# Post-norms with the weight product ahead of the rms, a halved last row block, and a transposed down projection for 16 tokens

## The diff under test

`post` multiplies by the norm's weight first, into the accumulator or the scratch buffer, and then, with the reciprocal rms, adds the product to the residual in one instruction. In the last row block of tile 8 the squares, both passes and the store go by halves of 512 columns. The down projection of tile 0 takes the weights as the stationary operand and the activations as the moving one; its result stands transposed (channels on partitions, 8 x 16 columns), is accumulated like that, is transposed once at the end and goes through a DRAM buffer into the layout of the norm.

```diff
@@ -298,6 +298,7 @@
     slab_s = nc.dram_tensor("slab_s", [9, 128, 8, 512], BF16).ap()
     wug_s = nc.dram_tensor("wug_s", [32, 128, 2, 8, 128], BF16).ap()
     wdn_s = nc.dram_tensor("wdn_s", [4, 128, 8, 1024], BF16).ap()
+    fs_s = nc.dram_tensor("fs_s", [8, DEC, 128], F32).ap()
     rot_s = nc.dram_tensor("rot_s", [128, 33, 2, 64], F32).ap()
 
     def sb(name, shape, dt):
@@ -640,18 +641,37 @@
         else:
             op("dve", lambda e: e.tensor_copy(out=dst, in_=src), [("pT",)], [tl["hk"][s]], 0.7)
 
-    def post(src_ap, src_res, out_ap, out_res, st_tile, sk, nm, s, m, wb_tile, wb_key, sq_out, sq_res, xs_):
+    def post(src_ap, src_res, out_ap, out_res, st_tile, sk, nm, s, m, wb_tile, wb_key, sq_out, sq_res, xs_, part=None):
 
         c = 12 * nxt(sk, nm) if sk == "sm" else 6 * nxt(sk, nm)
         ssa = st_tile[:m, c:c + 1]; aa = st_tile[:m, c + 1:c + 2]; ra = st_tile[:m, c + 2:c + 3]
         RS = ("st" + sk[1], c)
-        op("act", lambda e: e.activation(out=sq_out[:m, 0:1024], in_=src_ap, func=AF.Square, accum_out=ssa), src_res + [RS], [RS] + sq_res, c_act(1024, 0, 1))
-        op("dve", lambda e: e.tensor_scalar(out=aa, in0=ssa, scalar1=1.0 / D, scalar2=EPS, op0=ALU.mult, op1=ALU.add), [RS], [RS], 0.16)
-        op("pool", lambda e: e.tensor_tensor(out=ra, in0=aa, in1=negh[:m, 0:1], op=ALU.pow), [RS, ("negh",)], [RS], 0.8)
-        op("dve", lambda e: e.scalar_tensor_tensor(out=out_ap, in0=src_ap, scalar=ra, in1=wb_tile[:m, :], op0=ALU.mult, op1=ALU.mult),
-           src_res + [RS, wb_key], out_res, 1.28)
-        en, co = ("pool", 2.6) if wide[0] and sk == "sm" and X_POOL else ("dve", 1.22)
-        op(en, lambda e: e.tensor_tensor(out=x_sb[:m, xs_, :], in0=x_sb[:m, xs_, :], in1=out_ap, op=ALU.add), out_res + [("x", xs_)], [("x", xs_)], co)
+        gw = lambda hs: op("dve", lambda e: e.tensor_tensor(out=out_ap[:, hs], in0=src_ap[:, hs], in1=wb_tile[:m, hs], op=ALU.mult),
+                           src_of(hs) + [wb_key], out_of(hs), 0.15 + 0.00106 * (hs.stop - hs.start))
+        gx = lambda hs: op("dve", lambda e: e.scalar_tensor_tensor(out=x_sb[:m, xs_, hs], in0=out_ap[:, hs], scalar=ra, in1=x_sb[:m, xs_, hs], op0=ALU.mult, op1=ALU.add),
+                           out_of(hs) + [RS, ("x", xs_)], [("x", xs_)] if part is None else [("xh", hs.start // 512)], 0.15 + 0.0011 * (hs.stop - hs.start))
+        src_of = lambda hs: src_res if hs.stop - hs.start == D else [src_res[hs.start // 512]]
+        out_of = lambda hs: out_res if hs.stop - hs.start == D else [out_res[hs.start // 512]]
+        sq = lambda hs, ss: op("act", lambda e: e.activation(out=sq_out[:m, hs], in_=src_ap[:, hs], func=AF.Square, accum_out=ss), src_of(hs) + [RS], [RS] + sq_res, c_act(hs.stop - hs.start, 0, 1))
+        whole, halves = slice(0, D), (slice(0, 512), slice(512, D))
+        if part is None:
+            sq(whole, ssa)
+            op("dve", lambda e: e.tensor_scalar(out=aa, in0=ssa, scalar1=1.0 / D, scalar2=EPS, op0=ALU.mult, op1=ALU.add), [RS], [RS], 0.16)
+            op("pool", lambda e: e.tensor_tensor(out=ra, in0=aa, in1=negh[:m, 0:1], op=ALU.pow), [RS, ("negh",)], [RS], 0.8)
+            gw(whole)
+            gx(whole)
+        else:
+            sa2 = st_tile[:m, c + 3:c + 4]; a2 = st_tile[:m, c + 4:c + 5]
+            sq(halves[0], ssa)
+            op("dve", lambda e: e.tensor_scalar(out=aa, in0=ssa, scalar1=1.0 / D, scalar2=EPS, op0=ALU.mult, op1=ALU.add), [RS], [RS], 0.16)
+            gw(halves[0])
+            sq(halves[1], sa2)
+            op("dve", lambda e: e.scalar_tensor_tensor(out=a2, in0=sa2, scalar=1.0 / D, in1=aa, op0=ALU.mult, op1=ALU.add), [RS], [RS], 0.16)
+            op("pool", lambda e: e.tensor_tensor(out=ra, in0=a2, in1=negh[:m, 0:1], op=ALU.pow), [RS, ("negh",)], [RS], 0.8)
+            gw(halves[1])
+            for q, hs in enumerate(halves):
+                gx(hs)
+                part(q, hs)
 
     def tr_to(src_of, rsrc, dst, wk, m):
         op("pe", [lambda e, h=h: e.transpose(out=pT[:, h * 128: h * 128 + m], in_=src_of(h), identity=ident[:m, :m]) for h in range(H)],
@@ -945,13 +965,42 @@
         op("act", lambda e: e.activation(out=glS, in_=accS, func=AF.Gelu_apprx_tanh), [A_], [G_], 0.3)
         op("dve", lambda e: e.tensor_tensor(out=act_s[:, 8 * g:8 * g + 8, :], in0=ga_b, in1=glS, op=ALU.mult), [RK, G_], [("act_s", q) for q in range(8 * g, 8 * g + 8)], 0.29)
 
+    faF = Pm.rearrange("p h c -> p (h c)").bitcast(F32)[:, 128:256]
+
+    def down_s(tl, cs_, g):
+
+        al = [tl["aslot"][c] for c in cs_]
+        start, last = tl["done"] == 0, tl["done"] + len(cs_) == 32
+        tl["done"] += len(cs_)
+        pd, RD = pf_bank()
+        n = len(cs_)
+        op("pe", [lambda e, q=q, j=j: e.matmul(pd[:, j * DEC:(j + 1) * DEC], lhsT=wdn[:, cs_[q] % 8, j * 128:(j + 1) * 128], rhs=al[q][0],
+                                               start=(q == 0), stop=(q == n - 1)) for j in range(8) for q in range(n)],
+           [a[1] for a in al] + [("wdn", c % 8) for c in cs_], [RD], 8 * n * 0.029)
+        if start:
+            op("act", lambda e: e.activation(out=faF, in_=pd[:, 0:128], func=AF.Copy), [RD], [("faF",)], c_act(128))
+        else:
+            op("dve", lambda e: e.tensor_tensor(out=faF, in0=faF, in1=pd[:, 0:128], op=ALU.add), [RD, ("faF",)], [("faF",)], 0.29)
+        if last:
+            pt, RT = pf_bank()
+            tT = qf[:, 144:272]
+            op("pe", lambda e: e.transpose(out=pt[:, 0:128], in_=faF, identity=ident_f), [("faF",), ("ident_f",)], [RT], 0.4)
+            op("act", lambda e: e.activation(out=tT, in_=pt[:, 0:128], func=AF.Copy), [RT], [("fs", 1)], c_act(128))
+            dma(fs_s.rearrange("j t d -> (j t) d"), tT, [("fs", 1)], [("fs_s",)], ("fst",), 65536, lead=10.0)
+            RF = [("faccs", 0, 0), ("faccs", 0, 1)]
+            fa = facc_s[:DEC, 0, :]
+            dma(fa.rearrange("t (j d) -> t j d", j=8), fs_s.rearrange("j t d -> t j d"), [("fs_s",)], RF, ("fst2",), 65536, lead=10.0)
+            post(fa, RF, fa, RF, stat_f, "sf", 4, 0, DEC, wb_post_ffn, ("wb_post_ffn",), junk, [("junk",)], 8)
+            dma(ys, x_sb[:DEC, 8, :], [("x", 8)], [], ("y", 8), DEC * 4096)
+
     def down(tl, cs_, g):
 
+        if tl["t"] == 0:
+            return down_s(tl, cs_, g)
         fa, fk, al = tl["facc"], tl["fk"], [tl["aslot"][c] for c in cs_]
         start, last = tl["done"] == 0, tl["done"] + len(cs_) == 32
         tl["done"] += len(cs_)
-        if tl["t"]:
-            act_free.extend(a[1][1] for a in al if a[1][1] < act_n[0])
+        act_free.extend(a[1][1] for a in al if a[1][1] < act_n[0])
         n = len(cs_)
         for s in range(tl["ns"]):
             m = tl["msz"][s]
@@ -969,7 +1018,11 @@
                        [RD, (fk, s, half)], [(fk, s, half)], 0.69)
             if last:
                 RF = [(fk, s, 0), (fk, s, 1)]
-                post(fa[:m, s, :], RF, fa[:m, s, :], RF, stat_f, "sf", 4, s, m, wb_post_ffn, ("wb_post_ffn",), junk, [("junk",)], tl["slots"][s])
+                end = tl["t"] == 8 and s == 3
+                part = lambda q, hs: dma(tl["ydst"][s][:, hs], x_sb[:m, tl["slots"][s], hs], [("xh", q)], [], ("y", 9 + q), m * 2048)
+                post(fa[:m, s, :], RF, fa[:m, s, :], RF, stat_f, "sf", 4, s, m, wb_post_ffn, ("wb_post_ffn",), junk, [("junk",)], tl["slots"][s], part if end else None)
+                if end:
+                    continue
                 dma(tl["ydst"][s], x_sb[:m, tl["slots"][s], :], [("x", tl["slots"][s])], [], ("y", tl["slots"][s]), m * 4096)
 
     def ffn(parts, stage_i):
@@ -1038,7 +1091,7 @@
     P.handover([("yc", 0), ("yc", 1), ("hc_sb", 0), ("hc_sb", 1)], [("rt", q) for q in range(4)])
     P.handover([("hb", 0), ("hb", 1)], [("rto",)])
     P.handover([("qrot", q, h) for q in range(2) for h in range(2)], [("fs", q) for q in range(4)])
-    P.handover([("Pm",)], [("pos_fp",), ("inv_f",)])
+    P.handover([("Pm",)], [("pos_fp",), ("inv_f",), ("faF",)])
     P.stage = "rot"
     posinv = Pm.rearrange("p h c -> p (h c)").bitcast(F32)
     op("dve", lambda e: e.tensor_copy(out=posinv[:, 0:33], in_=pos_fp0), [("pos_fp0",)], [("pos_fp",)], 0.2)
@@ -1064,7 +1117,7 @@
     P.handover([("rt", q) for q in range(4)], [("yc", 0), ("yc", 1), ("hc_sb", 0), ("hc_sb", 1)])
     P.handover([("rto",)], [("hb", 0), ("hb", 1)])
     P.handover([("fs", q) for q in range(4)], [("qrot", q, h) for q in range(2) for h in range(2)])
-    P.handover([("pos_fp",), ("inv_f",)], [("Pm",)])
+    P.handover([("pos_fp",), ("inv_f",), ("faF",)], [("Pm",)])
     for t in range(3, 9):
         mixer([tiles[t]], t - 2)
         ffn([(tiles[t], range(32))], t - 1)
```

## What the kernel has to compute

```python
# D_MODEL = 1024, D_FF = 4096, SEQ = 4096, DEC_SEQ = 16, EPS = 1e-6
def rms_norm(x, w):
    xf = x.astype(jnp.float32)
    var = jnp.mean(xf * xf, axis=-1, keepdims=True)
    return (xf * lax.rsqrt(var + EPS)).astype(x.dtype) * w
...
    x = x + rms_norm(jnp.concatenate([o, yc], axis=-1) @ w_out, post_mix_w)
    # ConvFFN channel mixer
    h2 = rms_norm(x, pre_ffn_w)
    u, c_ffn_new = causal_dwconv(h2 @ w_up, c_ffn, ffn_conv_w)
    f = (jax.nn.gelu(u, approximate=True) * (h2 @ w_gate)) @ w_down
    x = x + rms_norm(f, post_ffn_w)
```

## Baseline

| what | value |
|---|---|
| time, median of 3 runs | 2044.03 us (2037.8 to 2418.83) |
| the profiled execution's own time | 2035.24 us |
| its span, slowest core (core 4) | 2033.7 us |
| spans of the other cores | 2012.9 to 2032.8 us |
| TensorE busy | 1968.1 us (97% of the span) |
| VectorE busy | 1282.0 us (63%) |
| ScalarE busy | 976.9 us (48%) |
| GpSimd busy | 479.8 us (24%) |
| granted TensorE clock, core 4 | 0.994 |

### Profiler output for the unedited kernel

One profiled execution on the slowest core, in us unless ns is written; L12 is line 12 of the kernel. 1 busy time (PEld: TensorE's weight loads), 2 busy tenths in 40 slices (PEclk: granted clock), 3 DMA queues, 4 the chain that ended last, 5 costly groups with the idle time before them and its releaser, 6 DMA issues.

```text
span 2033.7 us, 29432 instructions; the slowest of 8 cores (2012.9 to 2033.7 us)
## 1 busy us (share of the span) xinstructions
PE 1968.1 (97%) x10630; PEld 932.1 (46%) x10630; DVE 1282.0 (63%) x2317; ACT 976.9 (48%) x1929; POOL 479.8 (24%) x1031
## 2 busy tenths in 40 slices
PE   6998999999999999999999999999999999999997
PEld 3454444444544444444444444444444444444443
DVE  6677756668568655674656836668356755567445
ACT  6576784753444453444533444434534445334323
POOL 4654100102332421113211223104221132111001
PEclk9999999999999999999999999999999999999999
DMA  9946878976445544463435643446443544435332
GB/s 283 263 145 189 272 230 262 280 258 243 168 166 193 206 145 165 156 199 140 165 134 176 207 151 114 173 149 227 141 163 130 195 175 139 157 131 191 135 134 107
DMA packets 109522, 368.97 MB, mean 181 GB/s; under 512 B 8904, under 2 KB 43552, under 8 KB 97216
## 3 DMA queue, kind: packets, MB, share of 16 engines
q1 hardware_dynamic: 109104, 366.98, 53.2%
q10 hardware_dynamic: 272, 0.10, 0.0%
HBM read 313.43 MB, written 53.62 MB: 180 GB/s over the span
## 4 chain that ended last, share of the span: by engine, by line
PE 83%; DMA 8%; DVE 3%; ACT 3%; issue 1%; SPq 1%; POOL 0%; POOLq 0%; DVEq 0%; ACTq 0%
PE pF L903 33%; PE pF L962 20%; PE pM L713 9%; PE pM L752 7%; PE pM L851 5%; DMA wug<-wug_s 2%; DMA x_sb<-xp 2%; DMA wug<-w_in 2%; PE pM L903 1%; PE pT L634 1%; PE pM L962 1%; PE pF L713 1%; DMA v_sb<-w_down 1%; PE pT L657 1%; PE pF L752 1%
## 5 line engine op out<-in xcount | busy, mean ns | idle before, releaser
L903 PE MATMUL pF<-hT,wug 128*128 128x512 bf16 x3840 | 864.0, 381 | 16.2 <-DMA wug<-wug_s 7.1
L903 PEld LDWEIGHTS pF<-hT,wug 128*128 128x128 bf16 x3840 | 371.4, 98 | 455.5 <-DVE act L914 8.6
L962 PE MATMUL pF<-wdn,act 128*128 128x512 bf16 x1840 | 419.2, 379 | 7.4 <-DVE act L914 5.5
L906 ACT ACTIVATE up_sb<-pF 128x512 f32<-128x512 f32 x240 | 142.6, 594 | 347.0 <-PE pF L903 343.3
L962 PEld LDWEIGHTS pF<-wdn,act 128*128 128x128 bf16 x1840 | 177.9, 98 | 221.1 <-issue 7.3
L909 DVE SCALAR_TENSOR_TENSOR acc<-up_sb,cvec,acc 128x512 f32<-128x512 f32 x256 | 191.1, 747 | 134.6 <-ACT acc L908 134.4
L914 DVE TENSOR_TENSOR act<-pF,gl 128x512 bf16<-128x512 f32 x229 | 157.7, 689 | 139.5 <-ACT gl L913 124.3
L907 POOL COPY halo_f<-up_sb 128x2 f32<-128x2 f32 x256 | 70.2, 274 | 652.5 <-ACT up_sb L906 651.9
L913 ACT ACTIVATE gl<-acc 128x512 bf16<-128x512 f32 x256 | 159.8, 625 | 103.3 <-DVE acc L911 102.8
L713 PE MATMUL pM<-slab,hT 128*128 128x512 bf16 x856 | 199.5, 382 | 4.6 <-ACT slab L581 3.8
L911 DVE SCALAR_TENSOR_TENSOR acc<-up_sb,cvec,acc 128x512 f32<-128x512 f32 x256 | 198.7, 776 | 5.2
(11 more groups left out here) (368 smaller groups left out, 2256.2 us busy)
## 6 DMA issues: line engine op xcount, KB each, us to landing
wug<-wug_s SPq DMA_DIRECT2D x208, 512.0 KB, 3.9
wdn<-wdn_s SPq DMA_DIRECT2D x28, 2048.0 KB, 8.0
slab<-slab_s SPq DMA_DIRECT2D x54, 1024.0 KB, 5.4
x_sb<-xp SPq DMA_DIRECT2D x32, 512.0 KB, 8.0
stg<-w_up SPq DMA_DIRECT2D x32, 512.0 KB, 10.1
wug_s<-wug SPq DMA_DIRECT2D x32, 512.0 KB, 9.5
yp<-x_sb SPq DMA_DIRECT2D x32, 512.0 KB, 9.3
stg<-w_in SPq DMA_DIRECT2D x18, 512.0 KB, 10.0
```

Of the source, the lines that this page charges most:

```text
L903: op("pe", [lambda e, k=k, u=u, pp=pp: e.matmul(pp[:, :nt], lhsT=wug[:, sl, u, k, :], rhs=hT[:, k, :nt], start=(k == 0), stop=(k == 7)) fo ...
L906: op("act", lambda e: e.activation(out=upv[:, 2:2 + nt], in_=PU[:, :nt], func=AF.Copy), [RU, RUP], [RUP], c_act(nt))
L962: op("pe", [lambda e, q=q, hs=hs, m=m, cols=cols, pd=pd: e.matmul(pd[:m, :], lhsT=al[q][0][:, cols], rhs=wdn[:, cs_[q] % 8, hs], start=(q ...
```

## Timing with the edit

New time over old: 0.9902, so faster.

The kernel after takes 2019.72 us (median of 4 runs) where before it took 2041.97 us in the runs beside it. The ratio is 0.9902, with a 95% interval of 0.9888 to 0.9917: 20 us less, 17 to 23 us by the interval. Some executions ran at a disturbed clock, here one of after (2079.49 us) and one of before (2418.83 us), and all ratios of this document leave them out.

The account below looks back on a forecast made before the run. TensorE, busy 97% of the span, was taken as the bound, with VectorE setting the time only at the very end. Savings of 6 us (projection) and 4 us (end) from about 2040 gave 2030 us, range 2020 to 2041.

Parts of the forecast that it names:

- the projection: 16 tokens' down projection: 256 matmuls at 34 ns, 8.6 us, replace 64 taking 14.6 us, saving 6 us of TensorE.
- the end: After the last matmul: earlier last accumulation, shorter chain behind it and halved last store together save 4 us.
- the norms in the middle: Norms before the end: one pass shorter behind the power, but TensorE hardly waits for them, so no gain counted.
- 2 us sooner: At the end: weight product done while TensorE still runs, so the last accumulation ends about 2 us sooner.
- The chain after the accumulation: At the end: half square, power chain and two half passes take some 3 us instead of 4.6, saving 1.6 us.
- the halved store: At the very end: the last store is cut in half, which may give another 0.5 us.
- The way to the other side: Sample's DRAM trip holds the next tile's rotary buffer; TensorE's queue waits two trips of up to 9.3 us: near 2049 us.

## Afterwards

### Why the prediction got the direction and one term right, and half of the gain wrong

**The main cause.** The gain of 20 us hangs on the new order in the closing norms of the feed-forward part: the product with the norm's weight ahead of the rms. With only these norms put back to the old order (and the last row block whole, which alone made 2 us, no more than the noise) the kernel lost the whole gain: ratio to before 1.0002 (0.9986 to 1.0017), where the full change has 0.9902 (0.9888 to 0.9917). Putting the old projection back lost 7 us (ratio 0.9938), putting the old mixer norms back lost 5 us (0.9928), both with intervals that overlap that of the full change at their edges. These losses add up to more than 20 us, so the parts don't simply add: the runs fit the reading that TensorE's saved time is only worth something while the norms' chains keep up with it. The feed-forward norms were not timed without the two other parts.

**What was forecast.** 2030 us from about 2040, in three terms: 6 us from the projection, 4 us at the end, and nothing for the norms in the middle. Measured were 2019.72 us where the runs of before beside it had 2041.97, a gain of 20 us, and just under the range's lower end of 2020.

**The projection: forecast 6 us, right.** The price came from the same tokens' up and gate products, 34 ns for a matmul with 16 moving columns. The new ones took 28 ns each: 256 of them 7.1 us, against 14.6 us for the 64 wide ones, 7.5 us less. With the new norms in place the time shows about as much (0.9938 against 0.9902, 7 us). The Trainium skill, page "TensorE: Matmul & The Clock Gate", section "Back-to-back issue gap", gives an issue floor of about 25 ns for 1 to 64 moving columns; the trace's 28 ns lie near it. But the forecast took it for granted that TensorE time saved in a busy stretch is time saved, and alone it wasn't: with the projection as the only change the kernel took 2044.45 us, ratio 1.0022 (1.0011 to 1.0034). Near 640 us TensorE then waited 2.0 us for a pre-norm on VectorE and 1.6 us for a gelu that had waited for VectorE, and ran its next 16 matmuls at the half clock, 6.57 us instead of 3.62.

**The end: forecast 4 us, measured 2.7.** The time from the last gated product to the end of the span fell from 27.1 to 24.4 us. The mechanism named was right: the last accumulation stood in VectorE's queue behind passes that waited for the power, and with the weight product done during the power it ends 3 us sooner. Counted from the start of the last 64 matmuls, it ended after 18.05 us before (2024.80 + 0.68 - 2007.43) and after 15.03 us in the kernel with the last block whole (2006.72 + 0.68 - 1992.37, its core 2). The forecast said 2 us sooner, so this term was too small. Two sizes behind it were too large. The chain after the accumulation was to shrink by 1.6 us; it shrank by 0.3 us with the block whole, 8.2 to 7.9 us, because the power on GpSimd takes 1.46 us beside the wide weight product, which reads two SBUF operands, and 0.55 us when VectorE is free, and the new order puts that product right beside it. And the halved store was to give 0.5 us; the halves as a whole cost 0.6 to 0.7 us (24.4 us against 23.7 with the block whole), as the second half's square waits for the first half's mean, which stands behind a 1.28 us pass on VectorE. That the sum came out at 2.7 with 4 forecast is in part luck: the errors have different signs.

**The step that failed: "TensorE hardly waits for them, and I give them nothing".** This was said of the norms in the middle. TensorE was 97% busy, and no closing norm stood high among what it waited for. But the norm's price is paid elsewhere. At a tile boundary, VectorE has the old tile's closing passes and the new tile's chunks in one queue. At the boundary of tiles 4 and 5 the last closing pass ended 10.3 us behind the start of a run of 56 matmuls with the old order, and 6.8 us behind the start of the same run with the new. What the norm releases moves along: the stores, and with them the reload of the next tile's rows into the slots that they free. With the old order a store and a reload were issued at +0.6 and +1.0 us and the weights behind them landed at +15.9, with TensorE waiting for 1.6 us; with the new they were issued at -1.1 and -0.8, the weights landed at +14.8, and TensorE had the next mixer's transposes and first matmuls to run until +16.0. So the waits carried other names. On the slowest core, between 650 and 1950 us, waits for the up and gate weights were 6.6 us before and 0.5 us after; with only the feed-forward norms old they were 8.7 us. The median core shows it weaker, 2.9, 0.3 and 6.1 us, so these waits are a part of the gain and not all of it.

The stores' median landing, 9.3 us before and 4.4 after, is a tempting sign and a crude one. The landings form two groups, under 6 us and, for the most part, at 9 to 13, and what changed is that 14 stores instead of 20 are in the slow one (mean 7.8 and 6.8 us): at this boundary one store now goes out ahead of the 2 MB load of the down weights, and the two behind it still take 12.9 and 11.8 us. The transfers at the boundary are no fewer, and still crowded.

**The way to the other side.** It was said that the sample's trip through DRAM would hold the scratch buffer of the next tile's rotary for two landings of up to 9.3 us, and bring 2049 us. The 9.3 us were the median of the large stores' landings, not their longest (13.2 us on that core). The trip was shorter: its two transfers were issued at 490.4 and 498.3 us and landed after 7.9 and 4.7 us, 12.6 us in all. The next tile's first rotary did start late, at 510.56 us, right behind the sample's last pass on that buffer, but TensorE had 40 matmuls of the chunks to run meanwhile. What it did wait for was another thing, the longest wait of that stretch, 2.50 us at 510.7 us: the sample's two wide passes stand in VectorE's queue between a chunk's operations, and the gated product came late behind them. This cost is inside the gain that was measured. The larger stall came 130 us later, at the mixer norm near 640 us, and only without the new norms.

**What stays open.** The profiled executions differ by 15.3 us on the slowest core, the timed ones by 20 us. The runs of before that the ratios use spread from 2034.82 to 2044.03 us and its profiled one (2035.24) is among the quicker ones; how the remaining 5 us come about no trace shows. How much of each part's worth is the order that the list scheduler picked and how much is the shorter chain was not separated either, and this is the main rival left: with the norms alone new, the first stage took 2.9 us longer than before.

### What to carry to other kernels

Put the work of a norm that needs no rms beside the rms, also where the engine that waits seems never to wait for the norm: look at what the norm's last pass releases, the stores and the loads into the slots that they free. Read landing times one by one and not by their median, which can jump when one transfer of four changes its place. Before splitting a last block in halves, check that the second half depends on nothing that queues behind a wide pass, and before banking a saving on the busiest engine, ask which chain has just enough slack today.

### What the runs showed of the hardware beyond that

In every run that the ratios use, one core of each pair (0 and 1, 2 and 3, and so on) ended at least 6.1 us behind its neighbour. In the profiled run of before these differences were 17.5, 13.5, 15.7 and 18.4 us, and after the change 8.6, 12.3, 12.8 and 12.9 us. Which of the two is late changes from run to run. The later four ended at 2031.6 us in the mean before and 2015.3 after, 16.3 us less, the earlier four at 2015.3 and 2003.7, 11.6 us less. So some 5 us of the metric's gain are had only by the core that comes second in its pair. Before, TensorE's waits for transfers behind the first 20 us were 3.4, 9.2, 7.1 and 4.6 us on the later cores and 2.1, 2.9, 2.9 and 0.2 us on their neighbours. That is 4 us of the 16 us between them in the mean; where the rest comes from was not traced.

The power of a 128x1 column on GpSimd has two prices, which depend on what VectorE does at the time. Timeline of the end before, core 4:

```profile
2018.13 0.68 DVE L968 TENSOR_TENSOR f_acc<-f_acc,pF 128x512 f32<-128x512 f32 x1
...
2018.29 0.55 POOL L650 TENSOR_TENSOR stat_f<-stat_f,negh 128x1 f32<-128x1 f32 x1 [4.10 <-DVE stat_f L649]
...
2020.20 1.23 DVE L654 TENSOR_TENSOR x_sb<-x_sb,f_acc 128x1024 f32<-128x1024 f32 x1
2020.32 1.51 POOL L650 TENSOR_TENSOR stat_f<-stat_f,negh 128x1 f32<-128x1 f32 x1 [1.48 <-DVE stat_f L649]
```

It takes 1.51 us beside a wide addition of two SBUF operands (`x_sb`, `f_acc`), but 0.55 us beside an addition one of whose operands is in PSUM (`pF`), as it does beside an idle VectorE. All eight cores bear this out, for the powers that had one such pass beside them from the start. Before, 80 powers beside the wide addition took 1.46 to 1.53 us. After, the 232 beside the feed-forward norms' weight product, which reads the accumulator in SBUF, took 1.46 us each, and the 264 beside the mixer norms' weight product, which reads PSUM, took 0.54 to 0.56 us. The same reordering thus costs 0.9 us at the power in one norm and nothing in the other. Over the 32 powers of the feed-forward norms the mean went from 0.79 to 1.44 us, and this eats half of the 1.2 us that the new order takes out behind the power; in the last row block, whose power took 0.55 us before, it eats 0.9 us.
